# Channel sums of mixer A's LayerNorm taken in four 32-column tiles of TensorE

### Which function is being tuned?

```python
u = a_val * jax.nn.sigmoid(a_gate)                              # (B, S, 1024)
u = _causal_depthwise_conv(u, conv_a_w[l]) + conv_a_b[l]        # 31 taps
u = jax.nn.silu(_layernorm(u, ln_a_g[l], ln_a_b[l]))            # over the 1024 channels
y_a = jnp.einsum("bsc,cd->bsd", u, w_a_out[l]) + b_a_out[l]

def _layernorm(x, g, b):
    mu = jnp.mean(x, axis=-1, keepdims=True)
    var = jnp.mean(jnp.square(x - mu), axis=-1, keepdims=True)
    return (x - mu) * lax.rsqrt(var + LN_EPS) * g + b
```

### What does the change do?

The two 128-column masks are replaced by one mask of 32 columns (`cmask[:, 128:160]`). Each product now has 32 rows of output and goes to one of four partition ranges of bank 6: `cbf` and `csq` of one chunk to rows 0 to 31 and 32 to 63, those of the next chunk to rows 64 to 95 and 96 to 127. The sums are issued for two chunks at a time, behind the convolution of every even chunk, the newer of the two chunks being the one directly before; the buffers `cbf` and `csq` go from three to four each. In `lna_a` one VectorE reduction in place of two adds the 4 channel groups of bank 6 into `msq`. A new step `lna_sum` behind pair 17 multiplies `msq` by two f32 selection matrices of 128 x 128, which add the two row ranges of each kind of sum and spread them over all partitions in bank 7. The first normalisation steps move from pair 17 to pair 18. The selection matrices are one more load of 128 x 256 f32 at the start.

```diff
@@ -260,7 +260,7 @@
     xs = din("xs", [TPC + HALO, D])
     pvec_d = din("pvec", [128, NPV])
     wtab_d = din("wtab", [128, NG * LAGS * R])
-    cst_d = din("cst", [128, 256])
+    cst_d = din("cst", [128, 512])
     rows_d = din("rows", [1, 2048])
     bc_d = din("bc", [128, 6144])
     w_ada = din("w_ada", [D, 6 * D])
@@ -358,6 +358,9 @@
     halo = [sb(OFF_TQ + 1280 + i * 512, [128, KC, R, HALO // R], BF16, "halo") for i in range(2)]
     r_halo = [newres("halo%d" % i, OFF_TQ + 1280 + i * 512, 512) for i in range(2)]
 
+    sel = sb(OFF_TQ + 2560, [128, 256], F32, "sel")
+    r_sel = newres("sel", OFF_TQ + 2560, 1024)
+
 
     wb_ap = [sb(W0 + i * 8192, [128, 8, 512], BF16, "wb") for i in range(NWB)]
     wb_res = [[Res("wb%d%s" % (i, x_)) for x_ in "ab"] for i in range(NWB)]
@@ -709,7 +712,8 @@
         P1["load"](i)
     for i in range(4):
         sp.dma(arow[i], rows_d[0:1, i * 512:(i + 1) * 512], own("arow%d" % i), writes=[r_arow[i]])
-    sp.dma(cst_f, cst_d, own("cst"), writes=[r_cstf])
+    sp.dma(cst_f, cst_d[:, 0:256], own("cst"), writes=[r_cstf])
+    sp.dma(sel, cst_d[:, 256:512], own("sel"), writes=[r_sel])
     dve.op(lambda e: e.memset(eps_t, EPS), writes=[r_const])
     dve.op(lambda e: e.memset(eps2_t, EPS / (ALPHA * ALPHA)), writes=[r_const])
     dve.op(lambda e: e.memset(ones_f, 1.0), writes=[r_const])
@@ -848,20 +852,21 @@
         r_cb = [newres("cb%d" % q, OFF_CB + q * 2048, 2048) for q in range(16)]
         wt2 = [sb(OFF_WT + i * 5120, [128, 4, LAGS, 128], BF16, "wt") for i in range(2)]
         r_wt2 = [newres("wt%d" % i, OFF_WT + i * 5120, 5120) for i in range(2)]
-        cbf = [sb(OFF_TMP + 6144 + i * 1024, [128, 512], BF16, "cbf") for i in range(3)]
-        r_cbf = [newres("cbf%d" % i, OFF_TMP + 6144 + i * 1024, 1024) for i in range(3)]
-        csq = [sb(OFF_TMP + 9216 + i * 1024, [128, 512], BF16, "csq") for i in range(3)]
-        r_csq = [newres("csq%d" % i, OFF_TMP + 9216 + i * 1024, 1024) for i in range(3)]
-        smask = cmask[:, 128:256]
-        sgrp1, sgrp2 = PEGroup(pe, bank_res[6]), PEGroup(pe, bank_res[7])
+        cbf = [sb(OFF_TMP + 6144 + i * 1024, [128, 512], BF16, "cbf") for i in range(4)]
+        r_cbf = [newres("cbf%d" % i, OFF_TMP + 6144 + i * 1024, 1024) for i in range(4)]
+        csq = [sb(OFF_TMP + 10240 + i * 1024, [128, 512], BF16, "csq") for i in range(4)]
+        r_csq = [newres("csq%d" % i, OFF_TMP + 10240 + i * 1024, 1024) for i in range(4)]
+        smask = cmask[:, 128:160]
+        sgrp = [PEGroup(pe, bank_res[6]) for i in range(4)]
         pend = []
 
-        def flush_stats(left):
-            while len(pend) > left:
-                q_ = pend.pop(0)
-                t_ = q_ % 3
-                sgrp1.mm(bank_ap[6], smask, cbf[t_], [r_cmask, r_cbf[t_]], last=(q_ == 15), mark=[r_cbf[t_]])
-                sgrp2.mm(bank_ap[7], smask, csq[t_], [r_cmask, r_csq[t_]], last=(q_ == 15), mark=[r_csq[t_]])
+        def flush_stats():
+            while len(pend) >= 2:
+                for i in range(4):
+                    q_ = pend[i // 2]
+                    t_, r_ = ((cbf, r_cbf), (csq, r_csq))[i % 2]
+                    sgrp[i].mm(bank_ap[6][32 * i:32 * i + 32, :], smask, t_[q_ % 4], [r_cmask, r_[q_ % 4]], last=(q_ >= 14), mark=[r_[q_ % 4]])
+                del pend[0:2]
 
         def build_wt(q):
             t = wt2[q % 2]
@@ -880,14 +885,14 @@
                     o_ = HALO // R - m
                     grp.mm(bank_ap[bi][:, gi * NPH:(gi + 1) * NPH], wt2[q % 2][:, gi, m, :], ur[:, jb, g, j2, o_:o_ + NPH],
                            [r_wt2[q % 2]] + r_ur[jb], last=(m == LAGS - 1))
-            flush_stats(1)
+            flush_stats()
             dst = cbuf[:, jb, (q % 4) * 4:(q % 4) * 4 + 4, :]
             dve.op(lambda e: e.tensor_tensor(dst, grp4(bank_ap[bi]),
                                              pvec[:, PV_CAB + q * 4:PV_CAB + q * 4 + 4].unsqueeze(2).broadcast_to([128, 4, NPH]), ALU.add),
                    reads=[bank_res[bi], r_pvec], writes=[r_cb[q]])
             if q + 2 < 16:
                 build_wt(q + 2)
-            t = q % 3
+            t = q % 4
             act.op(lambda e: e.activation(grp4(cbf[t]), dst, AF.Identity), reads=[r_cb[q]], writes=[r_cbf[t]])
             act.op(lambda e: e.activation(grp4(csq[t]), dst, AF.Square), reads=[r_cb[q]], writes=[r_csq[t]])
             pend.append(q)
@@ -899,13 +904,18 @@
         L = {}
 
         def lna_a():
-            flush_stats(0)
-            for bk, dst_ in ((6, mean), (7, rstd)):
-                dve.op(lambda e: e.tensor_reduce(dst_, grp4(bank_ap[bk]).rearrange("p s n -> p n s"), mybir.AxisListType.X, ALU.add),
-                       reads=[bank_res[bk]], writes=[r_lna])
-            dve.op(lambda e: e.tensor_scalar(mean, mean, 1.0 / D, None, ALU.mult), reads=[r_lna], writes=[r_lna])
+            flush_stats()
+            dve.op(lambda e: e.tensor_reduce(msq, grp4(bank_ap[6]).rearrange("p s n -> p n s"), mybir.AxisListType.X, ALU.add),
+                   reads=[bank_res[6]], writes=[r_lna])
+
+        def lna_sum():
+            for i in range(2):
+                grp = PEGroup(pe, bank_res[7])
+                grp.mm(bank_ap[7][:, i * NPH:(i + 1) * NPH], sel[:, i * 128:(i + 1) * 128], msq, [r_sel, r_lna], last=True)
+            dve.op(lambda e: e.tensor_scalar(mean, bank_ap[7][:, 0:NPH], 1.0 / D, None, ALU.mult), reads=[bank_res[7]], writes=[r_lna])
             dve.op(lambda e: e.tensor_tensor(msq, mean, mean, ALU.mult), reads=[r_lna], writes=[r_lna])
-            dve.op(lambda e: e.scalar_tensor_tensor(rstd, rstd, 1.0 / D, msq, ALU.mult, ALU.subtract), reads=[r_lna], writes=[r_lna])
+            dve.op(lambda e: e.scalar_tensor_tensor(rstd, bank_ap[7][:, NPH:2 * NPH], 1.0 / D, msq, ALU.mult, ALU.subtract),
+                   reads=[bank_res[7], r_lna], writes=[r_lna])
             act.op(lambda e: e.activation(rstd, rstd, AF.Sqrt, bias=eps_t, scale=1.0), reads=[r_lna, r_const], writes=[r_lna])
 
         def lna_b():
@@ -968,8 +978,10 @@
                         conv_chunk(n_)
                     elif n_ == 16:
                         lna_a()
+                    elif n_ == 17:
+                        lna_sum()
                     else:
-                        if n_ == 17:
+                        if n_ == 18:
                             lna_b()
                             build_dg3(0)
                             build_dg3(1)
@@ -1328,10 +1340,12 @@
                 if 0 <= lag <= 30:
                     wtab[r, :, :, m, q] = caw[30 - lag][gch].T
     wtab = wtab.reshape(128, NG * LAGS * R)
-    cst = np.zeros((128, 256), np.float32)
+    cst = np.zeros((128, 512), np.float32)
     pi = np.arange(128)
     cst[:, 0:128] = (pi[:, None] % GC == pi[None, :] // R)
     cst[:, 128:256] = (pi[:, None] % R == pi[None, :] % R)
+    for i in range(2):
+        cst[:, 256 + 128 * i:384 + 128 * i] = cst[:, 128:256] * ((pi % 64) // R == 4 * i)[:, None]
     for col, vec in ((PV_LAG, ln_a_g), (PV_LAB, ln_a_b)):
         pv[:, col:col + NG] = np.repeat(f(vec).reshape(-1)[gch].T[:, None, :], R, axis=1).reshape(128, NG)
     ba = f(b_ada).reshape(6, D)
```

### What does the profiler show before the change?

How to read it: one execution, slowest core, us unless ns; L and a number is a source line. 1 busy time by engine, 2 the same in 40 slices (tenths; PEclk the granted TensorE clock), 3 DMA queues, 4 the chain that set the end, 5 groups by cost and what they waited for, 6 DMA issues and landing times.

```text
span 1188.4 us, 19065 instructions; the slowest of 8 cores (1185.0 to 1188.4 us)
## 1 busy us (share of the span) xinstructions
PE 1115.2 (94%) x6512; PEld 580.6 (49%) x6512; DVE 674.2 (57%) x1131; ACT 426.9 (36%) x754; POOL 162.6 (14%) x141
## 2 busy tenths in 40 slices
PE   1399999999999999999999999999999989999994
PEld 1265776444445677644444444444444434444441
DVE  6243766946653266588788767776045832210567
ACT  3231335834442233583466644556000034420000
POOL 4000011112100000111321021210150000003300
PEclk9999999999999999999999999999999989999998
DMA  9999776998646753398764694637955499554412
GB/s 214 151 170 174 112 104 88 178 183 160 72 72 92 109 88 46 50 176 156 125 121 97 125 155 108 124 72 172 183 78 99 94 209 169 84 83 72 71 54 88
DMA packets 151782, 141.93 MB, mean 119 GB/s; under 512 B 37860, under 2 KB 140516, under 8 KB 151432
## 3 DMA queue, kind: packets, MB, share of 16 engines
q0 software_dynamic: 104144, 86.65, 52.8%
q1 hardware_dynamic: 47544, 54.07, 16.6%
HBM read 202.04 MB, written 16.78 MB: 184 GB/s over the span
## 4 chain that ended last, share of the span: by engine, by line
PE 77%; DVE 11%; issue 5%; DMA 5%; ACT 1%; DVEq 0%; POOL 0%; another core or an unknown queue 0%; ACTq 0%; SPq 0%; POOLq 0%
PE bank L161 77%; DMA wada<-w_ada 4%; DVE slot L484 2%; DVE x1r L499 2%; DVE x1r L1122 1%; DVE gt L1120 1%; DMA y<-x1r 1%; DVE wo L1247 1%; DVE fT L1102 1%; PE bank L515 1%; DVE x L499 1%; DVE x L501 1%; DVE x L648 0%; DVEq L72 0%; ACT slot L489 0%
## 5 line engine op out<-in xcount | busy, mean ns | idle before, releaser
L161 PE MATMUL bank<-hT,wb 128*128 128x512 bf16 (+4 forms) x2304 | 414.7, 333 | 6.5 <-DVE hT L743 3.3
L161 PEld LDWEIGHTS bank<-hT,wb 128*128 128x128 bf16 x2304 | 222.2, 97 | 174.5 <-issue 15.2
L161 PE MATMUL bank<-h2T,wb 128*128 128x512 bf16 x1024 | 226.4, 381 | 6.6 <-ACT rr L1100 4.9
L161 PE MATMUL bank<-wb,fT 128*128 128x512 bf16 x1024 | 221.3, 379 | 1.0 <-ACT rr L1100 1.0
L161 PEld LDWEIGHTS bank<-h2T,wb 128*128 128x128 bf16 x1024 | 100.1, 98 | 127.7 <-issue 10.8
L161 PEld LDWEIGHTS bank<-wb,fT 128*128 128x128 bf16 x1024 | 100.2, 98 | 122.0 <-issue 1.5
L1102 DVE TENSOR_TENSOR fT<-rr 128x512 bf16<-128x512 bf16 x128 | 63.9, 514 | 98.9 <-ACT rr L1100 98.8
L1100 ACT ACTIVATE rr<-bank,pvec 128x512 bf16<-128x512 f32 x128 | 84.2, 683 | 97.4 <-PE bank L161 86.0
L489 ACT ACTIVATE slot<-slot,eps 128x1 f32<-128x1 f32 (+1 forms) x65 | 17.9, 291 | 275.4 <-DVE slot L486 257.4
L802 ACT ACTIVATE sg<-bank,pvec 128x396 f32<-128x396 f32 (+3 forms) x96 | 51.8, 541 | 93.1 <-PE bank L161 81.2
L1120 DVE TENSOR_TENSOR gt<-bank,g2b 128x512 f32<-128x512 f32 x32 | 21.7, 680 | 107.8 <-PE bank L161 107.8
(11 more groups left out here) (102 smaller groups left out, 1051.0 us busy)
## 6 DMA issues: line engine op xcount, KB each, us to landing
wb<-w_in POOLq DMA_DIRECT2D x18, 1024.0 KB, 14.4
wb<-w_up POOLq DMA_DIRECT2D x16, 1024.0 KB, 12.0
wb<-w_down POOLq DMA_DIRECT2D x16, 1024.0 KB, 9.8
wada<-w_ada POOLq DMA_DIRECT2D x12, 1024.0 KB, 21.2
wb<-w_in POOLq DMA_DIRECT2D x20, 512.0 KB, 11.3
xt<-xs SPq DMA_DIRECT2D x16, 512.0 KB, 12.4
x<-xs SPq DMA_DIRECT2D x16, 512.0 KB, 5.7
x1d<-x SPq DMA_DIRECT2D x16, 512.0 KB, 3.7
```

Source lines behind the costliest of these rows:

```text
L161: inst = pe.h.matmul(out, lhsT, rhs, start=self.first, stop=last)
```

### How long did it take before?

| | value |
|---|---|
| time, median of 3 | 1190.25 us (1190.23 to 1190.26) |
| time of the profiled execution | 1189.46 us |
| span of the profiled execution, slowest core | 1188.4 us |
| spans of the eight cores | 1185.0 to 1188.4 us |
| TensorE busy | 1115.2 us (94%) |
| VectorE busy | 674.2 us (57%) |
| ScalarE busy | 426.9 us (36%) |
| mean granted TensorE clock, by core | 0.992 to 0.995 of full speed |
| chain that ended last | TensorE 77%, VectorE 11%, issue 5%, DMA 5%, ScalarE 1% |

### Faster or slower?

The kernel now needs 0.77% less time.

The changed kernel took 1181.4 us (median of 4 runs; before 1190.24 us). The ratio is 0.9923, with a 95% interval of 0.9908 to 0.9937: 7.5 to 11 us less.

The account below looks back on a forecast made before the run. The prediction took TensorE to set the pace in the convolution chunks. Masks removed (-13.8 us), sets added (+9.3) and f32 matmuls (+1.6) summed to -2.9 us, about 1187.3 us, with a range of 1182.5 to 1193 us.

Parts of the forecast that it names:

- The four 32-column products stream through TensorE at the same time: Sums behind the convolution chunks: if the four tiles stream together, a set takes at least 0.215 us; estimated 0.58 with gaps.
- 13.8 us of masks: Convolution chunks: the removed masks' 64 matmuls of both batches, 0.215 us apart, save 13.8 us on TensorE.
- what a change of tile size costs: Around each of 16 sets: 0.16 us in, 0.16 out, 0.05 stagger; 0.58 us a set with the stream, 9.3 in all.
- The f32 matmuls: Four added f32 matmuls of 128 columns: 0.3 to 0.5 us each, 1.6 us in all.
- Moving the normalisation by one pair costs nothing: Normalisation steps moved by one pair: no cost while their result is wanted only some steps later.
- TensorE sets the pace here: Convolution chunks: TensorE busy 61.00 of 61.00 and 56.00 of 56.00 us, so time changed there reaches the end almost in full.
- The shorter lag of the sums: Sums behind the chunks: should not stall TensorE, as the newer chunk's squares end 1.1 us before the next sums start.
- The way to a slower kernel: Sums on TensorE: tiles run one after another and it still empties at 32 tile-size changes; adds 6.7 us, 1197 us; chance 0.15.

### Why was the prediction too cautious?

**What was forecast.** 1187.3 us, with a range from 1182.5 to 1193 us. Measured were 1181.4 us, so the direction was right, the gain three times as large as forecast (8.8 against 2.9 us), and the time 1.1 us below the range.

**The main cause.** The four 32-column products stream through TensorE at the same time. Where two wide masks cost 0.43 us of TensorE behind one chunk, four narrow products, here called a set, cost 0.42 us behind two chunks. In a stretch in which TensorE is busy all the time, 64 x 0.215 = 13.8 us of masks became 16 x 0.42 = 6.7 us of sets and 2 x 0.44 = 0.9 us of f32 matmuls, a gain of 6.2 us. The runs bear it out twice: with the normalisation moved alone, and the wide masks kept, the kernel took 0.9974 of the time before, with the full change 0.9923, a difference of 0.0051 or 6.1 us (known to about 2 us, as each ratio is known to about 0.0013); and from the first convolution matmul to the down projection the traces show 706.10 and 699.98 us, also 6.1 us. With the four products put on one column tile, so that they could only follow each other, a set cost 1.05 us and the gain was gone (ratio 1.0010).

**The term that was mis-sized: what a change of tile size costs.** I took 0.16 us on the way in, 0.16 on the way out and 0.05 of stagger, because a matmul's record, whose end is modelled, is 0.38 us long where the distance is 0.215, and came to 0.58 us a set, 9.3 us in all. Measured are 0.42 us and 6.7 us. Against one stream of 0.215 us only 0.2 us are left for both ways together: the set starts 0.15 us after the last convolution matmul in place of 0.06, and the next wide matmul 0.32 us after the last of the set in place of 0.215. So about 0.09 us is paid on the way in and 0.11 us on the way out, not 0.16 us each, and the stagger is 0.01 us in all. With sets of two products behind every chunk in place of four behind every second one, a set cost 0.41 us, so the 0.2 us does not depend on how many of the tiles are used, two or four. The Trainium skill, page "TensorEngine Tiling (Array Packing)", section Key Properties, says that tiles run in parallel and that a change of tiling mode drains TensorE: the trace agrees with the first by the common start, and the added 0.2 us of the round trip fits the second.

**The f32 matmuls were over-priced.** I took 0.3 to 0.5 us for each of the four, 1.6 us in all, from the record of an f32 pair of 512 columns. They hold TensorE for 0.44 us per batch, 0.9 us in all. With the sets this makes a sum for TensorE of -6.2 us in place of -2.9.

**"Moving the normalisation by one pair costs nothing".** It does not cost, it gains, and I had put this term at nothing. Before, TensorE waited 0.7 us for ScalarE at the end of the second batch's projection stage, where ScalarE was also busy with the normalisation. With that one line moved in the kernel before, the wait was gone, the stretch from the first convolution matmul to the down projection was 1.1 us shorter, and the time 1.7 to 4.4 us shorter. With the sums' 6.2 us this adds up to the 7.3 us that the stretch lost. How the 1.1 us comes about is not shown in full: over both batches the waits listed for TensorE on core 1 stay at 5.2 and 5.3 us, since others grew where this one went.

The three terms make 2.6 us (sets), 0.7 us (f32 matmuls) and 1.1 us (normalisation), together 4.4 of the 5.9 us by which the forecast missed the gain; 1.5 us stay open.

**What was right.** TensorE sets the pace here: it is busy for 58.00 of 58.00 us in the new trace too. The shorter lag of the sums did not stall it: every set behind a convolution chunk starts the same 0.15 us after it, on all cores. The way to a slower kernel, four tiles one after another, did not happen. With the four products put on one column tile, so that they had to follow each other, the time was 1.0010 of that before (1191.4 us), not the 1197 us that I had put on it, since a change of tile size costs less and the later normalisation helps.

**What stays open.** The time fell by 8.8 us and the stretch from the first convolution matmul to the down projection by 7.3. The difference of 1.5 us is within the interval of the time (7.5 to 11 us), but the move of the normalisation alone also gave more in time (3.1 us) than the trace of one execution shows (1.1 us). The time is that of the slowest core, and the profiled executions show two things that set it apart from the others. First, the slowest spans differ by 8.4 us (1188.4 on core 7 before, 1180.0 on core 0 after), and 8.0 of them lie in the stretch of these two cores (831.5 - 123.5 = 708.0 us against 823.9 - 123.9 = 700.0). Core 7 is one of two cores of the kernel before on which TensorE waits for VectorE's scaling of `wo` in the second batch; the scaling takes longer there, beside additions on GpSimd. The timeline of core 7 of the kernel before:

```profile
550.23 5.75 DVE L1247 TENSOR_TENSOR wo<-wo,g1b 128x512 bf16<-128x512 bf16 x3
550.55 4.88 POOL L637 TENSOR_TENSOR x<-x,bob 128x1024 f32<-128x1024 f32 x2 [6.63 <-DMA x<-xs]
...
557.32 1.89 PE L161 MATMUL bank<-wo,merged 128*128 128x512 bf16 x8 [0.64 <-DVE wo L1247]
```

On core 1 the same three operations of VectorE end before GpSimd's begin:

```profile
550.82 2.27 DVE L1247 TENSOR_TENSOR wo<-wo,g1b 128x512 bf16<-128x512 bf16 x3
...
554.87 4.66 POOL L637 TENSOR_TENSOR x<-x,bob 128x1024 f32<-128x1024 f32 x2 [10.38 <-DMA x<-xs]
```

Core 3 shows the same as core 7. The stretch is 708.02 us on those two cores and at most 707.25 us on the others; in the changed kernel it is at most 700.36 us on any core.

Second, the cores differ behind the stretch, in both kernels: from the first to the last start of a down projection matmul they need 336.3 to 339.8 us before and 335.4 to 339.6 us after. At about 960 us of the kernel before, TensorE waited 4.9 us for ScalarE on core 7, and then the granted clock was 0.50 (1.2 GHz); on core 2, with waits of 1.87 and 1.65 us, it stayed at 1.00 (2.4 GHz). The windows view of core 7 and of core 2 (stretch, its us, busy us by engine, clock, DMA share, GB/s):

```profile
962.00:968.00 6.00, 3.58 (x9) 1.35 (x10) 4.85 (x12) 3.58 (x6) 0.00 (x0) 0.50 1.08 136
962.00:968.00 6.00, 5.03 (x24) 2.34 (x25) 4.36 (x12) 4.84 (x8) 0.00 (x0) 1.00 1.07 150
```

How much of the 1.5 us either of them makes was not tried.

### What carries over to other kernels?

When the output of a matmul has at most 32 useful rows, give several products their own 32-row range of PSUM and issue them together: here four at once cost as much as two at once (0.42 and 0.41 us) and less than half of four in a row (1.05 us), so collect work until all four tiles are filled, since the round trip of about 0.2 us is paid once per set. That round trip is as long as one stream of 512 columns (0.215 us): two narrow products at once gained nothing over two wide masks (0.41 against 0.43 us). And when a change delays a side task by a step, try the delay by itself: here it was worth 1.1 us in the trace, without any of the new sums, and it would otherwise have been credited to them.

### What did the runs show of the hardware?

- Four products of 128 rows x 32 columns with 512 columns of moving data start within about 0.01 us of each other, and a set of four holds TensorE for 0.42 us; on one column tile they start 0.21 to 0.23 us apart and hold it for 1.05 us. Each record is 0.39 us, against 0.38 us for a wide one. The Trainium skill, page "TensorE: Matmul & The Clock Gate", section "Measured speedup vs the span model", gives the length of such a pack as that of one matmul and about 4 ns for each further tile: the trace agrees, with 0.01 us from the first start to the fourth.
- Going from wide matmuls to 32-column tiles and back costs about 0.2 us beyond the stream (0.42 - 0.215), the same for two tiles and for four.
- An f32 matmul of 128 x 128 with 128 moving columns stands in the trace as two records, and two such matmuls take 0.44 us of TensorE.
- Three bf16 multiplications on VectorE took 5.75 us where GpSimd made two f32 additions at the same time, and 2.27 us on a core where the additions came after them: on the first of these cores TensorE then waited 0.64 us for VectorE.
